# Hybrid gMLP and retention layer: first three x tiles loaded and normalised ahead of the w_in loads

### What does this kernel compute?

```python
def hybrid_layer(x, c, positions, w_ada, b_ada, g_pre, w_in, ...):
    mod = jnp.einsum('bd,de->be', jax.nn.silu(c), w_ada) + b_ada
    shift, scale, gate = jnp.split(mod, 3, axis=-1)
    h = rmsnorm(x, g_pre) * (1.0 + scale[:, None, :]) + shift[:, None, :]
    proj = jnp.einsum('bsd,de->bse', h, w_in)
    gu, gv, gg, rq, rk, rv, rg = jnp.split(proj, PROJ_SPLITS, axis=-1)
    y_gmlp = gmlp_branch(gu, gv, gg, gmlp_ln_g, gmlp_ws, gmlp_bs)
    y_ret = retention_branch(rq, rk, rv, rg, positions, ret_gn_g)
    y = jnp.concatenate([y_gmlp, y_ret], axis=-1)
    y = rmsnorm(jnp.einsum('bsm,md->bsd', y, w_out), g_post)
    return x + gate[:, None, :] * y
```

### What was edited?

A new function, `early_front`, is called for chunks 0, 1 and 2 between the w_ada loads and the w_in loads in program order. It loads x into tiles that are unused until the loop (ug[0], ug[1], srg[0]) and issues the RMSNorm of chunks 0 and 1 in full, that of chunk 2 up to rstd. Its scaling for chunk 2, which needs a free xsb tile, stays behind `front2(0)`. The calls of `front0` and `front1` for these chunks are gone; `front0(3)` is the first to use an x slot.

```diff
+        early_buf = {0: (ug[0][:].rearrange("p j t -> p (j t)"), ("ug", 0)),
+                     1: (ug[1][:].rearrange("p j t -> p (j t)"), ("ug", 1)),
+                     2: (srg[0][:].rearrange("p j t -> p (j t)"), ("srg", 0))}
+
+        def early_front(g, head=True, tail=True):
+            xs_, xkey = early_buf[g]
+            sl = g % NX
+            if head:
+                dma("sp", xs_, x_d[g * 128:(g + 1) * 128, :], f"xe{g}", w=[xkey])
+                add("act", lambda e: e.activation(out=junkA, in_=xs_, func=AF.Square, accum_out=ssq[:, sl:sl + 1]),
+                    r=[xkey], w=["junkA", ("ssq", sl)])
+                add("dve", lambda e: e.tensor_scalar(out=rtmp[:, sl:sl + 1], in0=ssq[:, sl:sl + 1], scalar1=1.0 / D, scalar2=EPS,
+                                                     op0=ALU.mult, op1=ALU.add), r=[("ssq", sl)], w=[("rtmp", sl)])
+                add("pool", lambda e: e.tensor_tensor(out=rstd[:, sl:sl + 1], in0=rtmp[:, sl:sl + 1], in1=neghalf[:, 0:1], op=ALU.pow),
+                    r=[("rtmp", sl), "neghalf"], w=[("rstd", sl)])
+            if tail:
+                xb = xsb[g % 2]
+                add("act", lambda e: e.activation(out=xb[:], in_=xs_, func=AF.Copy, scale=rstd[:, sl:sl + 1]),
+                    r=[xkey, ("rstd", sl)], w=[("xsb", g % 2)])
+
+        early_front(0)
+        early_front(1)
+        early_front(2, tail=False)
+
         for (c0, nm) in ((O_GG, "gg"), (O_GU, "gu"), (O_RG, "rg"), (O_GV, "gv"), (O_RQ, "rq"), (O_RK, "rk"), (O_RV, "rv")):
             wload(w_in, win_d, c0, 512, "w_" + nm, ("win", c0))
...
-        for g in range(3):
-            front0(g)
-        for g in range(MTC + 1):
-            front1(g)
-            if 3 + g < MTC + 2:
-                front0(3 + g)
-            if 0 <= g - 1 < MTC:
-                front2(g - 1)
-        for g in range(MTC, MTC):
-            front2(g)
+        assert MTC == 2
+        front0(3)
+        front2(0)
+        early_front(2, head=False)
+        front2(1)
         for s in range(G + 4):
```

### Where does the old version spend its time?

One profiled execution on the slowest core, in us unless ns is written; L12 is line 12 of the kernel. 1 busy time (PEld: TensorE's weight loads), 2 busy tenths in 40 slices (PEclk: granted clock), 3 DMA queues, 4 the chain that ended last, 5 costly groups with the idle time before them and its releaser, 6 DMA issues.

```text
span 874.6 us, 14939 instructions; the slowest of 8 cores (867.4 to 874.6 us)
## 1 busy us (share of the span) xinstructions
PE 659.8 (75%) x4584; PEld 398.1 (46%) x4584; DVE 487.1 (56%) x1468; ACT 387.0 (44%) x908; POOL 250.8 (29%) x324
## 2 busy tenths in 40 slices
PE   0237007846689898989899869898898989899974
PEld 0002004324446465655656436556464746465631
DVE  0002504055265848576665785766757584858584
ACT  0000016113365545556555545565556564653342
POOL 0011113023332415152332331423323233324221
PEclk9966557977789999999999979999999999999988
DMA  7557864316300403122222222222222221202113
GB/s 136 101 107 122 168 106 136 121 51 130 62 1 1 146 22 124 46 100 74 73 73 73 74 72 67 80 73 74 72 74 73 75 84 62 102 21 97 50 62 131
DMA packets 26777, 72.51 MB, mean 83 GB/s; under 512 B 2373, under 2 KB 11975, under 8 KB 26698
## 3 DMA queue, kind: packets, MB, share of 16 engines
q1 hardware_dynamic: 16010, 55.82, 18.5%
q0 software_dynamic: 10688, 15.74, 11.5%
HBM read 70.49 MB, written 16.78 MB: 100 GB/s over the span
## 4 chain that ended last, share of the span: by engine, by line
PE 45%; DVE 15%; DMA 14%; issue 10%; POOL 8%; ACT 7%; DVEq 0%; POOLq 0%; ACTq 0%; SPq 0%
PE ps L515 19%; PE ps L564 13%; PE ps L756 7%; DMA w_in_sb<-w_in 7%; DMA xbuf<-w_ada 5%; ACT onb L724 3%; ACT hT L492 2%; POOL gnr L716 2%; DVE hT L499 2%; DMA w_out_sb<-w_out 2%; DVE lnst L577 1%; DVE Sst L678 1%; DVE At L546 1%; DVE kT L627 1%; PE ps L299 1%
## 5 line engine op out<-in xcount | busy, mean ns | idle before, releaser
L564 PE MATMUL ps<-w_in_sb,hT 128*128 128x512 bf16 x1024 | 238.9, 394 | 45.4 <-ACT onb L724 45.4
L515 PE MATMUL ps<-hT,w_in_sb 128*128 128x256 bf16 x1536 | 176.2, 277 | 17.9 <-ACT vln L597 17.9
L564 PEld LDWEIGHTS ps<-w_in_sb,hT 128*128 128x128 bf16 x1024 | 101.1, 101 | 172.3 <-issue 66.5
L515 PEld LDWEIGHTS ps<-hT,w_in_sb 128*128 128x128 bf16 x1536 | 151.8, 99 | 39.3 <-issue 19.1
L756 PE MATMUL ps<-w_out_sb,yT 128*128 128x512 bf16 x512 | 118.9, 387 | 0.0
L473 ACT ACTIVATE xsb<-xbuf,rstd 128x1024 bf16<-128x1024 f32 x32 | 36.8, 1148 | 97.8 <-POOL rstd L470 97.8
L756 PEld LDWEIGHTS ps<-w_out_sb,yT 128*128 128x128 bf16 x512 | 49.7, 100 | 55.6 <-issue 4.4
L716 POOL TENSOR_TENSOR gnr<-gnr,neghalf 128x4 f32<-128x4 f32 x32 | 32.6, 1018 | 140.6 <-DVE gnr L715 133.5
L470 POOL TENSOR_TENSOR rstd<-rtmp,neghalf 128x1 f32<-128x1 f32 x32 | 19.4, 606 | 183.7 <-DVE rtmp L468 177.1
L597 ACT ACTIVATE vln<-ps,lnb,lnr 128x128 bf16<-128x128 f32 x128 | 48.1, 456 | 51.3 <-DVE lnb L591 51.3
L724 ACT ACTIVATE onb<-ps,gnb,gnr 128x128 bf16<-128x128 f32 x128 | 48.1, 456 | 45.8 <-DVE gnb L718 45.8
(11 more groups left out here) (132 smaller groups left out, 932.6 us busy)
## 6 DMA issues: line engine op xcount, KB each, us to landing
xbuf<-x SPq DMA_DIRECT2D x64, 512.0 KB, 5.0
out<-xbuf SPq DMA_DIRECT2D x32, 512.0 KB, 3.0
w_in_sb<-w_in POOLq DMA_DIRECT2D x14, 512.0 KB, 7.2
xbuf<-w_ada POOLq DMA_DIRECT2D x8, 768.0 KB, 9.6
xbuf<-w_in SPq DMA_DIRECT2D x8, 512.0 KB, 4.8
w_out_sb<-w_out POOLq DMA_DIRECT2D x4, 512.0 KB, 6.3
hT<-g_post_r SPq DMA_DIRECT2D x1, 512.0 KB
hT<-wsT SPq DMA_DIRECT2D x1, 256.0 KB
```

What stands on the lines that cost most here:

```text
L515: ins = e.matmul(ps[bk][:, 0:TM], lhsT=w_in[:, k, col0:col0 + 128], rhs=hsrc[:, k, :], start=(k == 0), stop=(k == 7))
L564: ins = e.matmul(ps[bk][:, :], lhsT=hsrc[:, k, c * 128:(c + 1) * 128], rhs=w_in[:, k, col0:col0 + 512], start=(k == 0), stop=(k == 7))
```

### How long did it take before?

| what | value |
|---|---|
| time, median of 2 runs | 875.46 us (875.13 to 875.79) |
| the profiled execution's own time | 876.21 us |
| its span, slowest core | 874.6 us (cores 867.4 to 874.6) |
| TensorE busy | 659.8 us, 75% |
| VectorE, ScalarE, GpSimd busy | 487.1, 387.0, 250.8 us |
| chain that ended last | PE 45%, DVE 15%, DMA 14%, issue 10%, POOL 8%, ACT 7% |

### What happened to the run time?

The edit hardly moved the run time (+0.23%).

The changed kernel takes 878.85 us in the median, the kernel before 876.95 us in the same series; the ratio is 1.0023 with a 95% interval of 1.0013 to 1.0033. The change costs 0.23%, about 2 us.

What follows compares the result with a forecast made beforehand. It took the kernel there as bound by GpSimd's stream of casting weight loads, then a short serial chain; 10 - 4 - 2.5 + 1 - 0.5, about 4 us gained, gave 871 us, between 863 and 877.

Steps and rivals of the forecast that it cites:

- The chain behind the last weight load goes away: After the last w_in load lands, only the rv projection follows; projA ends near 138 instead of 148.38 us, 10 us gained.
- The three rstd delay the w_in loads by up to 2 us, mostly hidden: On GpSimd, the three rstd placed ahead of the w_in loads delay the first by up to 2 us, mostly hidden.
- 1.5 MB of x in the w_ada stage cost up to 4 us: The early x loads, 1.5 MB, compete with the w_ada loads and cost up to 4 us.
- Five transfers for three beside the w_in stream: At about 96 us two x tiles and three exact q/k tiles leave together, costing about 2.5 us more.
- TensorE starts cold: TensorE waits between projections, so rv and the gates start at a low clock, costing 1 to 2 us.
- All later work only shifts: All later work, including the exact q/k part and the w_out loads, only shifts in time; no size given.
- Slower, about 878 us, if both stages pay 6 us for the traffic: Slower case: w_ada and w_in loads each pay 6 us for added traffic, and TensorE runs cold after; about 878 us.
- 1 us of overlap in the DMA: In the forecast's sum, 1 us is given back because costs overlap in the DMA.
- 0.5 us of small losses: In the forecast's sum, a last 0.5 us is subtracted; the prediction does not itemise it.

### Why was the prediction wrong?

The prediction was 871 us and faster; the kernel became 0.23% slower. The main cause of the measured outcome is that the three early rstd came to stand as a serial chain on GpSimd ahead of the w_in loads. From the issue of b_ada, the last piece of the w_ada stage, to that of the first w_in load the changed kernel takes 7.5 us, the kernel before 0.5 (mean of eight cores), and every projection waits for that stream. With nothing but the three squares moved ahead of the scalings the gap fell to 2.1 us and the ratio to the kernel before from 1.0023 (1.0013 to 1.0033) to 0.9980 (0.9953 to 1.0007). No single cost outweighs the gain. In the traces this one is the largest; in the time, taking it out brought 3.8 us, and holding back the tiles of the exact q/k part 3.3 us, which the intervals do not tell apart. But the tiles had 2.5 us in the forecast's sum, and the chain next to nothing.

Point by point:

- **The chain behind the last weight load goes away: 10 us gained.** Right. From the last w_in issue to the end of projB it was 30.6 us before and 20.0 after, and 19.7 to 20.3 in the five kernels made from the changed one; 10.6 us were gained, net of the cold TensorE below. The forecast had the last load land about 7.4 us behind its issue; in the changed kernel it took 5.3 us, about 2 us less, and that is about what the cold start cost.
- **The three rstd delay the w_in loads by up to 2 us, mostly hidden.** This is the step that failed. Up to 2 us is about what the three powers themselves take, 0.55 us each; the forecast did not follow where their inputs come from. ScalarE takes work in order, and per chunk that order is square, then scaling. The scaling of chunk 0 waits for GpSimd, so the square of chunk 1 waits too, and with it the second rstd: about 3.25 us for each round, two rounds, and 7.0 us with the last power. The round was there to be read in the kernel before, whose second power ran 3.26 us after its first. It was not hidden: 2.3 us came back in the first load (8.0 us to the next issue before, 5.8 after), the rest shifted all that follows.
- **1.5 MB of x in the w_ada stage cost up to 4 us.** b_ada came 3.5 us later in the changed kernel. With 64 of 1024 columns loaded it came 1.7 us earlier in one kernel and 2.2 in another than with full tiles. The direction is right, the size is between 2 and 6 us and open; spread from one profiled execution to the next (b_ada at 62.9 to 64.2 with full tiles) is part of it. Even with 64 columns b_ada came about 2 us behind the kernel before, and no run says why.
- **Five transfers for three beside the w_in stream: 2.5 us.** About right: 3.0 us in the mean of the cores (15.9 for 12.9). The interval between two pairs of w_in loads is 9.4 us undisturbed, 13.2 with three x tiles beside it, 17.4 with five tiles (traced cores). Holding the exact part's tiles back until the weights were in took the five to two and made the kernel 3.3 us faster. That fits the Trainium skill, "DMA: Bandwidth & Descriptors", section "Queues, rings and completion order": each DMA engine takes turns between the queues that have work, a packet at a time. The intervals above agree that the SyncE loads and the GpSimd loads slow each other (9.4, 13.2, 17.4 us); that the turns go by packets no run here shows.
- **TensorE starts cold: 1 to 2 us.** Right. In the changed kernel TensorE waited about 5 us before each later projection, its granted clock was 0.50, the lower level (1.2 GHz), from 90 to 140 us, and the eight matmuls of rv took 3.57 us, where a quarter of the 8.68 us before is 2.2. projB, 10.64 us on every core before, took 10.64 to 11.90. The forecast's sum held at most 0.5 us of this, but the gain of 10.6 us has it inside.
- **All later work only shifts.** Right for the change as far as one trace of each kernel goes: 1.3 us later at the exact part, about 2 us in the time. It is not shown to the microsecond: in each of the five kernels made from the changed one the time fell by 1 to 4 us more than the start of the exact part moved.
- **Slower, about 878 us, if both stages pay 6 us for the traffic.** The time came near that figure by coincidence. Neither stage paid 6 us (3.5 at b_ada, 3.0 under the tiles); the rest came from the chain of the three rstd, which this case did not hold.

The predicted sum was 4 us gained, with 1 us of overlap in the DMA and 0.5 us of small losses that no run shows by themselves. Counted anew from the traces (mean of eight cores): 10.6 gained, 7.0 lost at the head of the stream, 3.5 in the w_ada stage, 1.4 net in the stream, mostly 3.0 more under the five tiles against 2.3 less in the first load. That is 1.3 us lost.

### What carries over to other kernels?

An instruction moved ahead of a stream of loads on an in-order engine brings its whole chain of inputs with it: follow each input back through the other engines' order, and issue all first halves (square, sum) before any second half that waits for the engine in question. A load that is moved earlier also lets everything behind it in its queue go earlier; look at what that is and what it will share the transfer engines with. Where a change removes 10 us and the time does not follow, compare the issue of the first and of the last load with the trace before: the loss lies in front of the stream or in it.

### What did the runs show of the hardware?

The fourteen w_in loads, 512 KB each as written, took 66 us to issue (mean of the cores before). After the first they go out in pairs, and before each pair GpSimd stands about 8 us until an earlier load has landed. That wait is the kernel's own: `wload` records both halves of a weight group under one key, so the second half waits for the first to land, though they write different parts of the tile; the loads then go out as 1, 2, 2, 2, 2, 2, 2, 1, as the timeline has it. No run gave each half its own key, so what this wait costs is not known.

Delaying the stream's start cost less than the delay, because the first load then found the transfer engines free. In the changed kernel they were idle from 70 to 73 us (busy share 0.00), just before it was issued at 72.96, and it was 5.8 us to the next issue. In the kernel before it was issued at 61.99 while the end of w_ada was still landing: TensorE waited for that until 66.85, and the engines' busy share was 0.98 from 62 to 67 us. With the squares first it was the same (0.96 from 68 to 71 us). In these two the first load took 8.0 and 7.8 us (mean of the cores).
